# A two-block transformer kernel on one core: the convolved half of the first up projection with moving weights and VectorE block transposes

## The edit

Window a becomes plain like window g. ScalarE evacuates it with the norm factor as a per-partition scale, VectorE turns it into `hid` by block transposes behind slots g4 to g7, ScalarE does the first tap with the bias behind slot g7, from `hid` into `a_part` (the memory of `a_s`, seen as four blocks of 256 tokens). The other two taps go behind slots a0 and a1 of the next pair, the Gelu behind a2, the transposes of window g behind a4 to a7, the product behind g0, the split of it behind g1 (ScalarE, as before) and g2 (VectorE). The row of norm factors and POOL's two transfers for it are gone.

```diff
-            def up_low(i, w):
+            def up_evac_a(i, w):
+                act.wait_ge(rstd_done, NORM["out"] + 1)
                 reached(act, hid_made, i)
                 act.wait_ge(stage_used, w.end())
-                for c in range(4):
-                    act.activation(a_part[:, c, :], a_bank[c][:, S:2 * S], ACT.Copy).then_inc(a_low, 1)
+                for t in range(T):
+                    act.activation(a_s[:, t, :], acc[0][t][:], ACT.Copy, scale=rstd[:, NORM["out"], t:t + 1]).then_inc(acc_read[0], 1)
+
+            def up_first_tap(i):
+                act.wait_ge(a_turned, i + 1)
+                for kk in range(4):
+                    k = 4 * i + kk
+                    done = act.activation(a_part[:, kk, :], hid[:, kk, :], ACT.Identity, bias=convs[:, ds(k + KF * 3, 1)],
+                                          scale=convs[:, ds(k + KF * 2, 1)])
+                done.then_inc(first_tap, 1)
...
             def up_gelu(i):
                 act.wait_ge(conv_done, i + 1)
-                act.activation(hid[:], hid[:], ACT.Gelu).then_inc(hid_act, 1)
+                act.activation(a_part, a_part, ACT.Gelu).then_inc(hid_act, 1)
...
-                    return {1: [lambda: up_gelu(i)], 3: [lambda: up_evac_g(i, g)]}
+                    return {2: [lambda: up_gelu(i)], 3: [lambda: up_evac_g(i, g)]}
...
-                    hi(g, {1: [] if first else [lambda: up_split(i - 1)], 3: [lambda: up_low(i, a)]})
+                    hi(g, {1: [] if first else [lambda: up_split(i - 1)], 3: [lambda: up_evac_a(i, a)], 7: [lambda: up_first_tap(i)]})
...
-            def up_a(i, a):
-                for c in range(4):
-                    dve.wait_ge(a_low, 4 * i + c + 1)
-                    dve.tensor_tensor(a_part[:, c, :], a_bank[c][:, 0:S], a_part[:, c, :], ALU.add).then_inc(a_freed[c], 1)
-                dve.wait_ge(acc_read[0], 2 * a.block + 2)
-                dve.wait_ge(bank_read[X2], USE0[X2]["up"] + i + 1)
-                dve.wait_ge(rstd_row_landed, 16)
-                dve.tensor_tensor(a_part, a_part, rstd_row[:].to_broadcast([P, 4, S]), ALU.mult).then_inc(a_scaled, 1)
-
-            def up_turn(g, part):
+            def up_turn_a(i, a, part):
                 if part == 0:
+                    reached(dve, hid_lo, i)
+                    dve.wait_ge(acc_read[0], 2 * a.block + 2)
+                turn_blocks(a_s[:], hid, part, a_turned)
+
+            def up_turn(i, g, part):
+                if part == 0:
+                    dve.wait_ge(conv_done, i + 1)
                     dve.wait_ge(acc_read[1], 2 * g.block + 2)
-                turn_blocks(g_s[:], a_part, part, g_turned)
+                turn_blocks(g_s[:], hid, part, g_turned)
...
             def conv(i, tap):
+                if tap == 1:
+                    dve.wait_ge(first_tap, i + 1)
                 else:
+                    dve.wait_ge(conv_step, i + 1)
+                shift = 2 - tap
                 for kk in range(4):
+                    done = dve.scalar_tensor_tensor(a_part[:, kk, shift:S], hid[:, kk, 0:S - shift],
+                                                    convs[:, ds(4 * i + kk + KF * tap, 1)], a_part[:, kk, shift:S],
+                                                    ALU.mult, ALU.add)
+                done.then_inc(conv_step if tap == 1 else conv_done, 1)
...
-                    return {**{3 + q: [lambda q=q: up_turn(w, q)] for q in range(P // B)}, 7: [lambda: up_product(i)]}
+                    return {0: [lambda: conv(i, 1)], 1: [lambda: conv(i, 0)],
+                            **{4 + q: [lambda q=q: up_turn(i, w, q)] for q in range(P // B)}}
...
-                lo(g, {1: [] if first else [lambda: ffn_split(i - 1)],
-                       4: [lambda: up_a(i, a)], 5: [lambda: conv(i, 2)], 6: [lambda: conv(i, 1)], 7: [lambda: conv(i, 0)]}
-                   if phase == "up" else {} if first else {2: [lambda: glu_split(i - 1)]})
+                if phase == "up":
+                    products = {} if first else {0: [lambda: up_product(i - 1)], 2: [lambda: ffn_split(i - 1)]}
+                    lo(g, {**products, **{4 + q: [lambda q=q: up_turn_a(i, a, q)] for q in range(P // B)}})
+                else:
+                    lo(g, {} if first else {2: [lambda: glu_split(i - 1)]})
...
-            lo(ws[0], {**ffn_tail("up", FF // W - 1), 9: [lambda: ffn_split(FF // W - 1)]})
+            lo(ws[0], {**ffn_tail("up", FF // W - 1), 8: [lambda: up_product(FF // W - 1)], 10: [lambda: ffn_split(FF // W - 1)]})
...
             def ffn(phase, i, before, after):
                 a, g = pair_windows(phase, i)
-                if phase == "up":
-                    free(X1, "up", i)
-                    free(X2, "up", i)
-                    multiply_turned(a, a_bank, before=before, after=after)
-                    multiply(g, xt_hi, xt_lo)
-                else:
-                    multiply(a, xt_hi, xt_lo, before=before, after=after)
-                    multiply(g, xt_hi, xt_lo)
+                multiply(a, xt_hi, xt_lo, before=before, after=after)
+                multiply(g, xt_hi, xt_lo)
...
-            pool.wait_ge(rstd_done, NORM["out"] + 1)
-            pool.dma_start(rstd_scratch.rearrange("(t p) -> p t", p=P), rstd[:, NORM["out"], :],
-                           allow_slow_non_contiguous=True).then_inc(rstd_stored, 16)
-            pool.wait_ge(rstd_stored, 16)
-            pool.dma_start(rstd_row[:, 0, :], rstd_scratch.rearrange("(o s) -> o s", o=1).partition_broadcast(P).rearrange("p o s -> p (o s)"))\
-                .then_inc(rstd_row_landed, 16)
```

More of the change, by code:

```diff
@@ L93, in sandwich_kernel @@
         "out": (NB // 2, 16, 1, (1, 1, 0, 0)),
-        "up": (FF // W, 16, 1, (0, 0, FF // W, FF // W)),
+        "up": (FF // W, 16, 1, (0, 0, 0, 0)),
         "down": (NB // 2, KF, 1, (0, 0, 1, 0)),
@@ L162, in sandwich_kernel @@
     row_scratch = nc.dram_tensor("row_scratch", (MH + FH, S), F32).ap()
-    rstd_scratch = nc.dram_tensor("rstd_scratch", (S,), F32).ap()
     with ExitStack() as ctx:
@@ L227, in sandwich_kernel @@
         with ExitStack() as hidden:
-            ht_hi, ht_lo, rstd_row = group([("ht_hi", [P, KF, S], F32R), ("ht_lo", [P, KF, S], F32R),
-                                            ("rstd_row", [P, 1, S], F32)], hidden)
+            ht_hi, ht_lo = group([("ht_hi", [P, KF, S], F32R), ("ht_lo", [P, KF, S], F32R)], hidden)
         with ExitStack() as second:
@@ L257, in sandwich_kernel @@
         start_bank = [bank[0:2], acc[1]]
-        a_bank = [acc[0][0], acc[0][1], bank[X1], bank[X2]]
         blocks_of = {"out": hid, "down": hid, "last_down": turned, "gate": turned, "mix": turned, "out2": turned, "up2": hid}
@@ L343, in sandwich_kernel @@
         glu_lo = sem("glu_lo")
[L344 to L347, removed]
+        a_turned = sem("a_turned")
+        first_tap = sem("first_tap")
         g_turned = sem("g_turned")
@@ L1243, in _ @@
             before = ws[-1]
-            a_freed = [acc_read[0], acc_read[0], bank_read[X1], bank_read[X2]]
-            def up_a(i, a):
-                for c in range(4):
-                    dve.wait_ge(a_low, 4 * i + c + 1)
-                    dve.tensor_tensor(a_part[:, c, :], a_bank[c][:, 0:S], a_part[:, c, :], ALU.add).then_inc(a_freed[c], 1)
-                dve.wait_ge(acc_read[0], 2 * a.block + 2)
-                dve.wait_ge(bank_read[X2], USE0[X2]["up"] + i + 1)
-                dve.wait_ge(rstd_row_landed, 16)
-                dve.tensor_tensor(a_part, a_part, rstd_row[:].to_broadcast([P, 4, S]), ALU.mult).then_inc(a_scaled, 1)
@@ L1262, in conv @@
             def conv(i, tap):
-                if tap == 2:
-                    reached(dve, hid_hi, i)
-                    dve.wait_ge(a_scaled, i + 1)
-                else:
-                    dve.wait_ge(conv_step, 2 * i + 2 - tap)
+                if tap == 1:
+                    dve.wait_ge(first_tap, i + 1)
+                else:
+                    dve.wait_ge(conv_step, i + 1)
+                shift = 2 - tap
                 for kk in range(4):
[L1269 to L1273, removed]
-                    else:
-                        shift = 2 - tap
-                        done = dve.scalar_tensor_tensor(hid[:, kk, shift:S], src[:, 0:S - shift], taps, hid[:, kk, shift:S],
-                                                        ALU.mult, ALU.add)
@@ L1278, in conv @@
-                done.then_inc(conv_done if tap == 0 else conv_step, 1)
+                    done = dve.scalar_tensor_tensor(a_part[:, kk, shift:S], hid[:, kk, 0:S - shift],
+                                                    convs[:, ds(4 * i + kk + KF * tap, 1)], a_part[:, kk, shift:S],
+                                                    ALU.mult, ALU.add)
+                done.then_inc(conv_step if tap == 1 else conv_done, 1)
             def up_product(i):
```

## What the kernel has to compute

```python
h = rms_norm(x, ffn_norm_g[i])
u = h @ w_up[i]                       # 2048 x 11264
a, g = jnp.split(u, 2, axis=-1)       # each 256 x 5632
a = causal_dwconv(a, conv_w[i], conv_b[i])   # 3 taps along the tokens, per channel, plus bias
x = x + (jax.nn.gelu(a, approximate=False) * g) @ w_down[i]
```

## Baseline

| | |
|---|---|
| median of three runs | 2553.18 us |
| span of the profiled execution, first to last instruction | 2551.8 us |
| outside the span, against the median | 1.4 us |
| TensorE busy | 2541.6 us (100%) |
| VectorE busy | 1769.9 us (69%) |
| ScalarE busy | 1211.5 us (47%) |
| DMA | 483.79 MB, 190 GB/s |

### One profiled run, no edit

The page is one execution under the profiler, slowest core; times in us unless marked ns, Lnnn a source line. Parts: engine busy times, 40 slices in busy tenths (PEclk is TensorE's granted clock), DMA queues, the critical chain, the costliest instruction groups (busy, mean ns, idle before and its releaser), DMA issues.

```text
span 2551.8 us, 35509 instructions
## 1 busy us (share of the span) xinstructions
PE 2541.6 (100%) x11930; PEld 2135.2 (84%) x11930; DVE 1769.9 (69%) x2642; ACT 1211.5 (47%) x1502; POOL 73.0 (3%) x123
## 2 busy tenths in 40 slices
PE   9999999999999999999999999999999999999998
PEld 7889998888888888888887778888888888888887
DVE  6666668788787875556978866666757676765444
ACT  5545545555555544445544444444544444444443
POOL 2000000000000000001011100000000000000000
PEclk9999999999999999999999999999999999999999
DMA  7666656766666665666666556665666666666664
GB/s 218 192 179 169 163 179 189 204 189 189 192 193 189 190 198 186 199 194 195 198 177 180 169 188 192 195 192 184 197 193 190 196 189 197 189 195 205 199 193 156
DMA packets 359369, 483.79 MB, mean 190 GB/s; under 512 B 22984, under 2 KB 170640, under 8 KB 359024
## 3 DMA queue, kind: packets, MB, share of 16 engines
q1 hardware_dynamic: 352768, 476.13, 62.4%
q0 software_dynamic: 2112, 5.31, 0.9%
q10 hardware_dynamic: 4400, 1.19, 0.2%
HBM read 480.41 MB, written 2.14 MB: 189 GB/s over the span
## 4 chain that ended last, share of the span: by engine, by line
PE 96%; DVE 2%; issue 0%; ACT 0%; POOLq 0%; POOL 0%; DVEq 0%; ACTq 0%
PE acc L1600 27%; PE acc L1602 27%; PE acc L1601 27%; PE acc L1828 3%; PE X L1828 3%; PE X L1835 2%; PE acc L1835 2%; PE acc L1884 1%; PE acc L1883 1%; PE acc L1882 1%; DVE wlo L903 1%; PE X L1971 0%; PE X L1709 0%; PE T L1722 0%; DVE qkt_s L928 0%
## 5 line engine op out<-in xcount | busy, mean ns | idle before, releaser
L903 DVE TENSOR_TENSOR wlo<-raw,whi 128x1024 fp32r<-128x1024 f32 (+1 forms) x916 | 1099.6, 1205 | 675.6 <-ACT whi L512 671.8
L512 ACT ACTIVATE whi<-raw 128x1024 fp32r<-128x1024 f32 (+1 forms) x916 | 947.5, 1043 | 1037.4 <-PE acc L1602 867.4
L1600 PE MATMUL acc<-whi,xt 128*128 128x512 f32 (+1 forms) x1824 | 701.4, 385 | 1.1 <-DVE wlo L903 0.8
L1602 PE MATMUL acc<-whi,xt 128*128 128x512 f32 (+1 forms) x1824 | 696.0, 382 | 0.0
L1601 PE MATMUL acc<-wlo,xt 128*128 128x512 f32 (+1 forms) x1824 | 695.8, 381 | 0.0
L1600 PEld LDWEIGHTS acc<-whi,xt 128*128 128x128 f32 x1824 | 342.5, 188 | 63.7 <-DVE wlo L903 1.7
L1602 PEld LDWEIGHTS acc<-whi,xt 128*128 128x128 f32 x1824 | 342.3, 188 | 61.5
L1601 PEld LDWEIGHTS acc<-wlo,xt 128*128 128x128 f32 x1824 | 342.5, 188 | 60.6
L1600 PE MATMUL acc<-whi,ht_hi 128*128 128x512 f32 x616 | 239.7, 389 | 0.0
L1602 PE MATMUL acc<-whi,ht_lo 128*128 128x512 f32 x616 | 239.7, 389 | 0.0
L1601 PE MATMUL acc<-wlo,ht_hi 128*128 128x512 f32 x616 | 239.6, 389 | 0.0
(11 more groups left out here) (323 smaller groups left out, 2288.1 us busy)
## 6 DMA issues: line engine op xcount, KB each, us to landing
raw<-in_w_up_dram SPq DMA_DIRECT2D x176, 512.0 KB, 3.8
raw<-in_w_down_dram SPq DMA_DIRECT2D x176, 512.0 KB, 4.3
raw<-in_w_gate_up_dram SPq DMA_DIRECT2D x176, 512.0 KB, 4.3
raw<-in_w_in_dram SPq DMA_DIRECT2D x256, 256.0 KB, 3.3
raw<-in_w_out_dram SPq DMA_DIRECT2D x64, 512.0 KB, 3.8
raw<-in_w_in_dram SPq DMA_DIRECT2D x64, 512.0 KB, 3.7
raw<-in_w_in_dram SPq DMA_DIRECT2D x128, 192.0 KB, 3.0
raw<-in_w_ple_gate_dram SPq DMA_DIRECT2D x32, 512.0 KB, 4.8
```

The costliest lines, as they stand in the source:

```text
L512: act.activation(whi[:, s, :, 0:w.width], raw[:, s, :, 0:w.width], ACT.Copy).then_inc(hi_made, 1)
L903: dve.tensor_tensor(wlo[:, s, :, 0:w.width], raw[:, s, :, 0:w.width], whi[:, s, :, 0:w.width].bitcast(F32), ALU.subtract).then_inc(lo_made, 1)
L1600: pe.matmul(out_, h_, wh_, start=(j == 0 and kk == 0), stop=False)
L1602: done = pe.matmul(out_, l_, wh_, start=False, stop=(j == w.n - 1 and kk == KS - 1))
```

## Measured

Run time went up by 0.94%.

The changed kernel takes 2577.55 us (median of 4 runs, 2577.02 to 2577.73) against 2553.31 us of the kernel before on the same chip: ratio 1.0094, 95% interval 1.0081 to 1.0107. That is 24.2 us slower; the prediction was 2577, 24 slower. The span is 2575.3 us.

The account below looks back on a forecast made before the run. Bound: TensorE before the change, afterwards a chain of waits through ScalarE and VectorE, 46.60 us per pair against 44.02. Over the pairs -0.2 + 23.2 + 1.3 = 24.3, so 24 us slower, 2577 us; own range 2568 to 2585, whole 2562 to 2593.

Parts of the forecast that it names:

- TensorE's part: Plain instead of turned products in window a: 0.48 us less per pair, 5.3 us over 11 pairs, if TensorE stays the bound.
- The chain: Eight steps through ScalarE and VectorE, added from start to start: 46.60 us per pair, against 43.54 that TensorE needs.
- steps 1 and 4: VectorE's splits and quarter transposes, of g in slots a4 to a7 and of a in g4 to g7: 12.24 us each.
- Step 5: ScalarE after the last quarter transpose: first tap, table load at the loop body's head, split of a0: 4.48 us.
- The first tap: ScalarE's four operations with scale and bias pointers: 0.604 us each, 2.14 together, 2.05 to the next start.
- step 7: Last tap, Gelu, ScalarE's split of a3: 3.77 us, with Gelu's table load inside the wait for the tap, at nothing.
- Pairs: Pair 0 0.2 us shorter, pairs 1 to 9 23.2 more together, pair 10 1.3 more: 24.3 us in sum.
- A: Rival: TensorE stays the bound, 3.06 us of the chain not there, 5.3 us faster, 2547.9; chance 0.07.
- B: Rival: no table load on the chain at the loop's head, nine passes lose 1.30 us, 2565.7; chance 0.08.
- C: Rival: a second table load's worth on the chain, 1.30 us in ten passes, 13 more, 2590; chance 0.12.
- D: Rival: TensorE's clock falls in the new gaps, a slot taking 5.44 us instead of 2.72, about 2600; chance 0.05.
- a lead of 5 us: Slack of the splits ahead of TensorE at slot a0 in the kernel before: 5 us, used up in the first loop pass.

Follow-up runs that it names:

- experiment 4: The kernel before with plain products in window a and everything else kept, convolved half computed from other numbers: 2547.75 us, ratio 0.9978.
- experiment 3: The changed kernel with a plain copy in place of the Gelu, so both table loads of a pair go: 2562.96 us.
- experiment 1: The changed kernel reordered, no instruction added or removed: first tap behind a0 of the next pair, other taps behind a1 and a2, Gelu behind a4: 2547.66 us, ratio 0.9977.

## Afterwards

### Why the prediction was right

The forecast held in its size and, point by point, in its mechanism.

**TensorE's part.** 5.3 us was worked out, 5.5 measured (experiment 4). The plain slots of window a run like those of window g.

**The chain.** From start to start on the rows of after: four splits and transposes of g (from 636.77) 12.12 us (put at 12.24); split g0 to split g2 over the product 4.55 (4.46); to the split of g4 3.41 (3.42); four splits and transposes of a, 610.26 to 622.36, 12.10 (12.24); from there over the first tap and the table load to the split of a0, 622.36 to 627.08, 4.72 (4.48); to the last tap at 630.94, 3.86 (3.86); to the split of a3 at 634.67, 3.73 (3.77); to the split of a4 at 636.77, 2.10 (2.13). Sum 46.59, put at 46.60. So good an agreement is partly luck: two errors cancel. The first quarter transpose of each four starts 1.14 behind its split and not 1.26, which makes steps 1 and 4 shorter by 0.1 each. Step 5 is longer by 0.24: I let the first tap start 0.04 after the last transpose, and it starts 0.24 after it. The chain of waits shows why:

```profile
621.91 0.45 DVE hid L931
622.38 0.08 ACTq L710
622.60 0.09 ACT a_s L710
```

In the loop the addresses of tap and bias depend on the loop's counter, and ScalarE's sequencer works them out (ACTq) only when the wait is over. Pair 0, which is written out, is the control: there the same operation starts 0.04 after the last transpose (481.02 + 1.79 = 482.81, tap at 482.85), and the 40 register operations of this line all belong to the ten loop passes, from 529.2 on:

```profile
481.02 1.79 DVE L931 STREAM_TRANSPOSE hid<-a_s 32x256 f32<-32x256 f32 x4
482.85 2.08 ACT L710 ACTIVATE a_s<-hid,convs 128x256 f32<-128x256 f32 x4 [4.00 <-DVE hid L931]
L710 ACTq FUSED_REGOPS  x40: 74/74/84, 529.2 to 949.0; - x40
```

The rest of step 5's error is the load, which starts 2.10 after the first tap and not 2.05, because it does not overlap the fourth tap. The product's high part, whose place in `ht_hi` goes by the counter, also starts late, 0.14 after the product in place of 0.04.

**The first tap** was put at 0.604 us each and 2.14 for four, from rows with one pointer operand; it measured 0.587 (median) and 2.08.

**The table load** lies at the head of the loop body and on the chain, as step 5 had it; it is worth 1.40 (experiment 3) and not 1.30. Gelu's own load is hidden, as step 7 had it (628.96 to 630.24, inside a wait that ends at 632.63).

**Pairs.** From TensorE's first product of one pair to that of the next: pair 0 took 44.62 where it took 44.89 in the kernel before (0.2 less was forecast), the nine of 46.6 are there, and pair 10, which passes into the down stage without a load at its head, took 45.25 (907.88 to 953.13; 45.3 was forecast).

**The waits of TensorE.** Ten were forecast before a0, of about 2.8 us. There are nine before a0, six of 2.7 and three of 1.3 to 1.5, and one of 1.36 before the first slot of the down stage. None is recorded around g0, where the forecast had put the rest of its 3.06. A recorded wait starts at the modelled end of the last product; from 578.69, where that product starts, to 581.77 it is 3.08, and at the full rate it would be 0.23, so a recorded 2.69 is a delay of 2.85.

**The rivals.** A needed 3.06 us of the chain to be missing; no step was missing. B is the case of experiment 3: 2562.96, where B gave 2565.7. C: no second load is on the chain, and after a load the next operation starts 0.01 us later (624.70 + 1.28 to 625.99). The drain of some 1.38 us that the Trainium skill, "ScalarE: Activation LUTs", section "What ACT_TABLE_LOAD costs", adds to a switch does not appear in any of these rows, even here, where it would be on the chain; the measurement decides. D: the clock did fall, in three of the six waits of 2.7 us before a0; in the other three it stayed at 1.00. The Trainium skill, "TensorE: Matmul & The Clock Gate", Part 1, says that an idle TensorE falls back to the low clock; the first three agree with that, the other three do not show it. The fall did not cost time, for the reason that D itself gave: one slot at the low clock is absorbed. The pass after such a stretch waits 1.45, 1.33 or 1.27 and not 2.7, and the period stays at 46.59. D's price for a whole slot was too high: at a granted clock of 0.50 the products start 0.43 us apart (582.36, 582.79, 583.22), which makes some 5.1 us for twelve, an estimate, and not 5.44.

**POOL.** The removed transfers had been put at nothing; experiment 4 still has them and takes what experiment 1 takes, 2547.75 against 2547.66.

### What to carry to other kernels

Where several engines work through fixed sequences and hand results to each other, add up one full round from start to start, waits included, and compare it with the round of the engine that should set the time; shares of busy time (70% and 48% here) and even the load per round (39.0 of 43.5 us) say nothing about it. A piece that will have to wait belongs behind the split of the next slot and not ahead of it: moving one line, the first tap from behind g7 to behind a0, turned 24 us of loss into 5.6 us of gain. And a lead of 5 us is spent once, after which each round pays in full.

### What had not been expected

- The low clock comes in some idle stretches and not in others of the same length: of the six waits of 2.7 us before a0 in the loop, in three (ending at 581.77, 721.52 and 861.29 us) the granted clock went to 0.50 shortly before they ended and stayed there for some 3 us; in three (ending at 535.19, 674.94 and 814.70) it was 1.00 throughout. No run here shows what decides. The pass after each low stretch waits only 1.3 to 1.5 us. The first of the three made slot a0 4.18 us long (581.77 to 585.95) where a slot takes 2.72, and no round longer.
- A table load between two operations of ScalarE costs 1.40 us and not its 1.28.
- An operation of ScalarE in the loop whose operands are addressed by the loop's counter starts 0.14 to 0.24 us after the wait before it ends (product's high part, first tap); with fixed operands it is 0.03 to 0.04 (Gelu, the first tap of pair 0).
